# Compressing keys and values with the tokens as the stationary operand, in four column groups of TensorE

## The chip, the cores and the metric

One core of one Trainium2 chip runs the whole program. The metric is the device time of one launch in microseconds (us); the number for a kernel is the median of several launches.

## The reference, cut to what matters

The reference is a two-layer decoder over 256 tokens with a model width of 2048, all in float32. Nearly all of its arithmetic is large projections. Layer 0 has an attention mixer, and one branch of it attends to compressed keys and values. The compression is the only thing that the change touches:

```
def compress(kv, pe, w1, w2):                 # kv: 256 tokens, 2 groups, 128 dims
    ch = kv.reshape(b, s // 16, 16, h, d)     # 16 chunks of 16 positions
    lo = ch[:, :-1] + pe[:16]                 # 15 windows: first half
    hi = ch[:, 1:] + pe[16:]                  # and second half
    z = einsum('bnlhd,lde->bnhe', lo, w1[:16]) + einsum('bnlhd,lde->bnhe', hi, w1[16:])
    return einsum('bnhe,ef->bnhf', gelu(z), w2)
```

So for each of 32 positions l there is a product of (2 groups x 15 windows = 30 rows of 128 dims) with a 128x128 matrix w1[l], and the 32 products are added into z, which has 30 x 128 elements. This is done once for keys (kind 0) and once for values (kind 1): 64 products in all. Then come gelu and the product with w2.

## The kernel before, in words

The program is a stream of 512 KB slots of weights. For each slot SyncE loads `raw` from HBM (L453), ScalarE rounds it to `w_hi` (L557), VectorE forms `w_lo = raw - w_hi` (L808), and TensorE multiplies (L1348 to L1350): for each of two blocks of 128 tokens and each of two k-tiles three matmuls, hi x hi, hi x lo and lo x hi, each with 512 columns, so twelve matmuls a slot. There is a ring of four slots, so ScalarE and VectorE may be up to four slots ahead, and each frees or waits for a slot by a semaphore: ScalarE waits for `w_used` before it rounds slot t, that is, until TensorE is done with slot t - 4.

The work of the attention is laid between the slots by hand. Behind the twelve matmuls of slot t TensorE calls `attention(t)`; ScalarE and VectorE call their own `attention(t)` just before they split slot t + 4, since they are four ahead. What happens at which t is given by the constants on L208 to L215. Those that matter here:

- `AT_CZ` = 31: VectorE adds the position vectors to the two halves of the windows and writes `cz[kind]` (L1067).
- `AT_Z` = (32, 36): TensorE runs `compress(kind, part)` (L1397) behind slots 32 to 35 for keys and 36 to 39 for values, in four parts of 8 positions. In each call the stationary operand is w1[l] (128 x 128, float32) and the moving operand are the 30 window rows (L1405). All 32 add into the same 30 columns of one PSUM bank, `ps[:, EX + kind, 0:30]`, which then holds z with the 128 output dims on the partitions. The last one raises `z_done`.
- ScalarE applies gelu to it (L694) in its `attention(35)` and `attention(39)`, and writes `gz`.
- `AT_W2` = 41: TensorE multiplies `gz` with w2 (`compress_out`, L1414 and L1416). Then follow the scores of the compressed branch (L1424), their transposition (L1435) and their product with the values (L1445).

A float32 matmul of the program stands in the trace as two weight loads and two matmuls, one behind the other. The 64 products of the compression are 128 rows of each kind. The large projections use a type in which one matmul of the program is one load and one matmul in the trace.

GpSimd only writes constants at the start (L525 to L543).

Of the kernel before, what the change touches and what calls it, by code (L numbers as in the profile page):

```python
# [26 lines left out]
F32 = mybir.dt.float32  # L27
F32R = mybir.dt.float32r
BF16 = mybir.dt.bfloat16
ALU = mybir.AluOpType  # L30
ACT = mybir.ActivationFunctionType
AX_X = mybir.AxisListType.X

P = 128
NT = 2
S = NT * P
# [11 lines left out]
HD = 128  # L48
NCMP = 15
CSTR = 16  # L50
# [158 lines left out]
AT_SOFTPLUS, AT_LAM = 10, 12  # L209
AT_GATES = 28  # L210
AT_CZ, AT_Z, AT_W2, AT_CSCORE = 31, (32, 36), 41, 42
AT_CT = 45


# [17 lines left out]
def trunk(nc, x, p, g_mix, g_ffn, g_ple, g_final, w_in_attn, cmp_pe_k, cmp_w1_k, cmp_w2_k,  # L232
# [6 lines left out]
    with ctx:  # L239

        base = (nc.sbuf_base + 63) // 64 * 64
# [4 lines left out]
        def at(name, shape, dt, offset):  # L246
            return nc.alloc_sbuf_tensor_at(name, [P, *shape], dt, offset=offset)

        def put(name, shape, dt=F32):
# [13 lines left out]
        pT_off = top[0]  # L263
# [34 lines left out]
        w1 = [at("w1_k", [32, HD], F32, a_off + 16384),  # L298
              at("w1_v", [32, HD], F32, s_off + 28672)]
# [14 lines left out]
        sc_s = at("sc_s", [16, 16], F32, s_off + 56064)  # L314
        gz = at("gz", [2, 2 * NCMP + 2], F32, s_off + 57088)

        prob = at("prob", [2, CW], F32, pT_off)
        prob2 = at("prob2", [S], F32, pT_off + 4096)
        probT = at("probT", [2, 3 * P], F32, pT_off + 5120)
# [13 lines left out]
        ps = ctx.enter_context(nc.psum_tensor("ps", [P, 8, CW], F32))  # L333
        TP, EX = 4, 6

        def sem(name):
            return ctx.enter_context(nc.semaphore(name))
# [22 lines left out]
        map0_scored = sem("map0_scored")  # L360
        scored, softmin, expd, prob_ready = sem("scored"), sem("softmin"), sem("expd"), sem("prob_ready")
        pT_made, pT_ready, pv_done, o_done = sem("pT_made"), sem("pT_ready"), sem("pv_done"), sem("o_done")
        cz_ready, z_done, gelu_done, w2_done, kv_cmp = (sem("cz_ready"), sem("z_done"), sem("gelu_done"),
                                                        sem("w2_done"), sem("kv_cmp"))
        c_scored, c_shift, c_exp, c_prob = sem("c_scored"), sem("c_shift"), sem("c_exp"), sem("c_prob")
# [150 lines left out]
        def _(pool):  # L516
# [25 lines left out]
                                                 pattern=[[-CSTR, 16]], channel_multiplier=1))  # L542
            nc.gpsimd.memset(tiny[:], 0.0).then_inc(consts, 1)  # L543


        @block.scalar
        def _(act):
# [132 lines left out]
            def attention(t):  # L680

                if t == AT_SOFTPLUS:
                    act.wait_ge(sp_arg, 1)
                    nc.scalar.activation(sp_t[:, 1], sp_t[:, 0], ACT.Exp, scale=-1.0).then_inc(sp_exp, 1)
                if t == AT_LAM:
                    act.wait_ge(lam_dots, 1)
                    nc.scalar.activation(tiny[:, 2:4], tiny[:, 0:2], ACT.Exp).then_inc(lam_exps, 1)
                if t == AT_GATES:
                    act.wait_ge(turn_used, turn_no(named["gkvc"], 0, 1))
                    nc.scalar.activation(gates_sb[:], gates_sb[:], ACT.Sigmoid).then_inc(gates_ready, 1)  # L690
                if t - 3 in AT_Z:
                    kind = AT_Z.index(t - 3)
                    act.wait_ge(z_done, kind + 1)
                    nc.scalar.activation(gz[:, kind, 0:2 * NCMP], ps[:, EX + kind, 0:2 * NCMP],  # L694
                                         ACT.Gelu_apprx_tanh).then_inc(gelu_done, 1)
                if t == AT_CSCORE + 1:
                    act.wait_ge(c_shift, 1)
                    nc.scalar.activation(sc_s[:, :, 0:NCMP], sc_s[:, :, 0:NCMP], ACT.Exp, scale=HD ** -0.5
                                         ).then_inc(c_exp, 1)
                if AT_CT <= t < AT_CT + 4:  # L700
                    b = t - AT_CT
                    act.wait_ge(c_T, b + 1)
                    if b >= 2:
                        act.wait_ge(c_pv, b - 1)
                    nc.scalar.activation(pc_T[0:NCMP, b % 2],
                                         ps[0:NCMP, EX, :].rearrange("p (a t) -> p a t", a=4),
                                         ACT.Copy).then_inc(c_Tr, 1)
                if (u := unit_at(t, 2)) is not None:
                    act.wait_ge(pT_made, u + 1)
                    if u < 16:  # L710
                        if u >= 2:
                            act.wait_ge(pv_done, u - 1)
                        o, n = probT[:, u % 2], 3 * P
                    else:
                        hd, m = divmod(u - 16, NT)
                        o = probTd[:, hd, (0, P)[m]:(P, 3 * P)[m]]
                        n = P * (m + 1)
                    nc.scalar.activation(o, ps[:, TP + u % 2, 0:n], ACT.Copy).then_inc(pT_ready, 1)
                if (u := unit_at(t, 0)) is not None:
                    act.wait_ge(softmin, u + 1)  # L720
                    for n, cols in enumerate(unit_parts(u)):
                        pr = prob[:, u % 2, cols]
                        ins = nc.scalar.activation(pr, pr, ACT.Exp, scale=-1.0, bias=nmax[:, u % 2, n:n + 1],  # L723
                                                   accum_out=esum[:, u % 2, n:n + 1])
                    ins.then_inc(expd, 1)
                for grp, heads in heads_at(t - 1):
                    for hd in heads:
                        act.wait_ge(o_done, 16 + hd + 1)
                        for m in range(NT):
                            n = NT * hd + m  # L730
                            if n:
                                act.wait_ge(b_sq, n)
                            nc.scalar.activation(junk[:, 0:P], o_all[:, m, (HEADS + hd) * P:(HEADS + hd + 1) * P],
                                                 ACT.Square, accum_out=ssqb[:, m, hd:hd + 1]).then_inc(b_sq, 1)
                if t in AT_NORM:
                    g = AT_NORM.index(t)
                    act.wait_ge(b_ms, g + 1)
                    r4 = rstdb[:, :, 4 * g:4 * g + 4]
                    nc.scalar.activation(r4, r4, ACT.Sqrt).then_inc(b_rms, 1)
                for c in AT_OUT.get(t, ()):  # L740
                    turn_split(X["B"], 4 * c, named["out0"].turn0 - 8 + 2 * c,
                               lambda kt: gcol[:, kt:kt + 1])
# [536 lines left out]
        def _(pe):  # L1279
# [119 lines left out]
            def compress(kind, part):  # L1399

                pe.wait_ge(w1_in[kind], 16)
                pe.wait_ge(cz_ready, kind + 1)
                for l in range(8 * part, 8 * part + 8):
                    x30 = cz[kind][:, l // CSTR].rearrange("p g (n l) -> p g n l", l=CSTR)[:, :, :, l % CSTR]
                    ins = nc.tensor.matmul(ps[:, EX + kind, 0:2 * NCMP].rearrange("p (g n) -> p g n", g=2),  # L1405
                                           w1[kind][:, l], x30, start=(l == 0), stop=(l == 2 * CSTR - 1))
                if part == 3:
                    ins.then_inc(z_done, 1)

            def compress_out():  # L1410

# [104 lines left out]
            def attention(t):  # L1516

                for kind in range(2):
                    if AT_Z[kind] <= t < AT_Z[kind] + 4:
                        compress(kind, t - AT_Z[kind])  # L1520
                if t == AT_W2:
                    compress_out()
                if AT_CSCORE <= t < AT_CSCORE + NT:
                    compressed_scores(t - AT_CSCORE)
                if AT_CT + 1 <= t < AT_CT + 5:
                    compressed_value(t - AT_CT - 1)
                if AT_CT <= t < AT_CT + 4:
                    compressed_turn(t - AT_CT)
                if (u := unit_at(t, 0)) is not None:
                    score_unit(u, 0)  # L1530
                if (u := unit_at(t, 3)) is not None and u < 16:
                    value_unit(u)
                if (u := unit_at(t, 2)) is not None:
                    turn_unit(u)
                if (u := unit_at(t, 0)) is not None:
                    score_unit(u, 1)
                for grp, heads in heads_at(t):
                    for hd in heads:
                        value_unit(16 + hd)
                for c in AT_OUT.get(t, ()):  # L1540
                    if c >= 2:
                        pe.wait_ge(o_ready, c - 1)
                    pe.wait_ge(o_done, 16)
                    transpose4(lambda m, f: o_all[:, m, c * CW + f * P:c * CW + (f + 1) * P],
                               named["out0"].turn0 - 8 + 2 * c)
# [33 lines left out]
            for a in range(3):  # L1579
                ins = nc.tensor.transpose(ps[:, EX + 1, a * P:(a + 1) * P], vrow[:, a], ident[:])  # L1580
# [64 lines left out]
```

## Time and profile before

| | |
|---|---|
| median of 3 runs | 2412.03 us (2411.86 to 2412.25) |
| the profiled execution | 2410.8 us |
| its span in the trace | 2409.0 us |
| TensorE (PE) busy | 2388.3 us, 99% of the span |
| weight loads (PEld) busy | 1976.8 us, 82% |
| VectorE (DVE) busy | 1460.9 us, 61% |
| ScalarE (ACT) busy | 1136.6 us, 47% |
| GpSimd (POOL) busy | 3.2 us |
| HBM | 184 GB/s mean |
| granted TensorE clock, mean | 0.998 of full |

The span is the time from the first to the last instruction in the trace; the execution's own time lies 1.8 us above it. A row of a timeline gives the start, the duration and how many instructions it merges. A matmul's duration is its latency, which is longer than the distance to the next matmul, as they are pipelined: what a matmul costs the stream is the distance from its start to the next start.

### The profile page before, as it was taken

What the parts mean: (1) busy time and instruction counts of PE and PEld (TensorE: products, weight loads), DVE (VectorE), ACT (ScalarE), POOL (GpSimd) and SP (SyncE); (2) the same over time, 40 slices, a digit from 0 to 9 for tenths busy, and PEclk for the clock granted to TensorE, in tenths of its full rate; (3) what the DMA queues carried; (4) which work ended last, traced back from release to release, by engine and by line L of the source; (5) the groups of instructions that cost most, each with busy time, mean ns of one, the idle gap of its engine ahead of it and who ended that gap; (6) DMA issues with size and microseconds to landing.
All of it is one profiled execution on the core that took longest, in us unless ns stands there. A gap on an engine that the chain in (4) does not pass through costs nothing.

```text
span 2409.0 us, 29399 instructions
## 1 busy us (share of the span) xinstructions
PE 2388.3 (99%) x10934; PEld 1976.8 (82%) x10934; DVE 1460.9 (61%) x1964; ACT 1136.6 (47%) x1470; POOL 3.2 (0%) x17
## 2 busy tenths in 40 slices
PE   9999999999999999999999999999999999999998
PEld 8888778888888888888888888888888888888886
DVE  5545666567666676444566677557666676644455
ACT  5425555544444444444454575454444444444454
POOL 0000000000000000000000000000000000000000
PEclk9999999999999999999999999999999999999999
DMA  7744445666666666555557455666666666555564
GB/s 228 229 122 123 123 131 175 184 198 187 198 192 192 193 191 197 191 189 191 191 186 239 145 163 169 191 187 191 197 192 192 193 191 197 193 190 190 190 208 141
DMA packets 234330, 443.86 MB, mean 184 GB/s; under 512 B 16216, under 2 KB 21376, under 8 KB 234112
## 3 DMA queue, kind: packets, MB, share of 16 engines
q1 hardware_dynamic: 234192, 442.62, 60.0%
q8 instruction: 59, 0.97, 0.2%
q14 instruction: 31, 0.25, 0.0%
q10 hardware_dynamic: 48, 0.02, 0.0%
HBM read 440.49 MB, written 2.10 MB: 184 GB/s over the span
## 4 chain that ended last, share of the span: by engine, by line
PE 96%; DVE 2%; ACT 1%; DMA 1%; issue 0%; ACTq 0%; DVEq 0%
PE ps L1348 30%; PE ps L1350 30%; PE ps L1349 30%; PE ps L1302 1%; PE ps L1561 1%; PE ps L1474 1%; PE ps L1405 1%; DMA raw<-in_w_in_rec_dram 1%; DVE w_lo L808 1%; ACT w_hi L557 0%; PE ps L1486 0%; PE ps L1511 0%; ACT prob L723 0%; PE ps L1445 0%; PE ps L1512 0%
## 5 line engine op out<-in xcount | busy, mean ns | idle before, releaser
L808 DVE TENSOR_TENSOR w_lo<-raw,w_hi 128x1024 fp32r<-128x1024 f32 x820 | 998.8, 1220 | 864.0 <-ACT w_hi L557 859.2
L557 ACT ACTIVATE w_hi<-raw 128x1024 fp32r<-128x1024 f32 x820 | 862.3, 1055 | 1054.0 <-PE ps L1350 1028.0
L1348 PE MATMUL ps<-w_hi,xa_hi 128*128 128x512 f32 x1664 | 647.9, 389 | 0.0
L1350 PE MATMUL ps<-w_hi,xa_lo 128*128 128x512 f32 x1664 | 647.4, 389 | 0.0
L1349 PE MATMUL ps<-w_lo,xa_hi 128*128 128x512 f32 x1664 | 647.3, 389 | 0.0
L1350 PEld LDWEIGHTS ps<-w_hi,xa_lo 128*128 128x128 f32 x1664 | 312.4, 188 | 65.0
L1349 PEld LDWEIGHTS ps<-w_lo,xa_hi 128*128 128x128 f32 x1664 | 312.4, 188 | 64.6
L1348 PEld LDWEIGHTS ps<-w_hi,xa_hi 128*128 128x128 f32 x1664 | 312.4, 188 | 64.4
L1348 PE MATMUL ps<-w_hi,xb_hi 128*128 128x512 f32 x864 | 348.0, 403 | 4.3 <-DVE xb_lo L877 2.3
L1350 PE MATMUL ps<-w_hi,xb_lo 128*128 128x512 f32 x864 | 337.2, 390 | 0.0
L1349 PE MATMUL ps<-w_lo,xb_hi 128*128 128x512 f32 x864 | 336.5, 389 | 0.0
L1348 PE MATMUL ps<-w_hi,hid_hi 128*128 128x512 f32 x704 | 274.4, 390 | 0.0
L1350 PE MATMUL ps<-w_hi,hid_lo 128*128 128x512 f32 x704 | 274.0, 389 | 0.0
L1349 PE MATMUL ps<-w_lo,hid_hi 128*128 128x512 f32 x704 | 273.9, 389 | 0.0
L1348 PEld LDWEIGHTS ps<-w_hi,xb_hi 128*128 128x128 f32 x864 | 162.3, 188 | 40.7 <-issue 4.6
L1350 PEld LDWEIGHTS ps<-w_hi,xb_lo 128*128 128x128 f32 x864 | 162.2, 188 | 35.0
L1349 PEld LDWEIGHTS ps<-w_lo,xb_hi 128*128 128x128 f32 x864 | 162.5, 188 | 31.6
L891 DVE STREAM_TRANSPOSE sg<-stage 32x256 f32<-32x256 f32 x352 | 153.3, 436 | 5.7
L1350 PEld LDWEIGHTS ps<-w_hi,hid_lo 128*128 128x128 f32 x704 | 132.1, 188 | 27.5
L1349 PEld LDWEIGHTS ps<-w_lo,hid_hi 128*128 128x128 f32 x704 | 132.2, 188 | 27.2
L1348 PEld LDWEIGHTS ps<-w_hi,hid_hi 128*128 128x128 f32 x704 | 132.2, 188 | 27.2
L723 ACT ACTIVATE prob<-prob,nmax 128x128 f32<-128x128 f32 (+1 forms) x64 | 28.6, 448 | 56.3 <-DVE nmax L1120 56.3
(206 smaller groups left out, 1038.8 us busy)
## 6 DMA issues: line engine op xcount, KB each, us to landing
raw<-in_w_ffn_gate_dram SPq DMA_DIRECT2D x176, 512.0 KB, 4.4
raw<-in_w_ffn_up_dram SPq DMA_DIRECT2D x176, 512.0 KB, 4.3
raw<-in_w_ffn_down_dram SPq DMA_DIRECT2D x176, 512.0 KB, 4.0
raw<-in_w_in_attn_dram SPq DMA_DIRECT2D x88, 512.0 KB, 3.7
raw<-in_w_ple_gate_dram SPq DMA_DIRECT2D x64, 512.0 KB, 4.1
raw<-in_w_in_rec_dram SPq DMA_DIRECT2D x64, 512.0 KB, 4.1
raw<-in_w_out_attn_dram SPq DMA_DIRECT2D x32, 512.0 KB, 4.1
raw<-in_w_out_rec_dram SPq DMA_DIRECT2D x32, 512.0 KB, 4.2
```

The costliest lines, as they stand in the source:

```text
L557: nc.scalar.activation(w_hi[:, s, 0:n], raw[:, s, 0:n], ACT.Copy).then_inc(hi_ready, 1)
L723: ins = nc.scalar.activation(pr, pr, ACT.Exp, scale=-1.0, bias=nmax[:, u % 2, n:n + 1], accum_out=esum[:, u % 2, n:n + 1])
L808: nc.vector.tensor_tensor(w_lo[:, s, 0:n], raw[:, s, 0:n], w_hi[:, s, 0:n].bitcast(F32), ALU.subtract).then_inc(lo_ready, 1)
L891: ins = nc.vector.transpose(dst, src)
L1302: ins = nc.tensor.transpose(o, src(m, f), ident[:])
L1348: nc.tensor.matmul(o, xh[:, k, tok], w_hi[:, s, wk], start=(k == 0), stop=False)
L1349: nc.tensor.matmul(o, xh[:, k, tok], w_lo[:, s, wk], start=False, stop=False)
L1350: ins = nc.tensor.matmul(o, xl[:, k, tok], w_hi[:, s, wk], start=False, stop=(k == nkt - 1))
L1405: ins = nc.tensor.matmul(ps[:, EX + kind, 0:2 * NCMP].rearrange("p (g n) -> p g n", g=2), w1[kind][:, l], x30, start=(l == 0), stop=(l == ...
L1474: ins = nc.tensor.matmul(ps[:, EX, cols], q_t[:, m * P:(m + 1) * P], k_t[:, 0:(m + 1) * P], start=True, stop=True)
L1561: ins = nc.tensor.matmul(ps[:, EX + g, e * S:(e + 1) * S], lru_w[:, g, n, k, e * P:(e + 1) * P], xc[:, 2 * n + k], start=(k == 0), stop=(k ...
```

## The change

The two operands of the compression change places. The 30 window rows of position l become the stationary operand (128 x 30) and w1[l] becomes the moving operand (128 x 128, so 128 columns). The result of one product is then 30 partitions x 128 columns. Position l goes to the column group q = l mod 4 of the array, columns 32q to 32q + 29, and writes partitions 32q to 32q + 29 of the PSUM bank `EX + kind`. Each group adds up its own 8 positions. The parts are now two of 16 positions, behind slots 32 and 33 for keys and 36 and 37 for values.

Then ScalarE copies the four strips of 30 partitions to `z_q[kind]` in SBUF (its `attention(34)` and `attention(38)`), whose other rows GpSimd has set to zero at the start. TensorE adds and turns them by one float32 matmul behind slot 35 or 39: `z_q` (128 x 128) is the stationary operand, `sel` (128 x 30, four 32-row identity blocks one below the other, made by GpSimd at the start) the moving one. The result has the old form, in columns 256 to 285 of the same bank. ScalarE applies gelu in its `attention(36)` and `attention(40)`.

```
+AT_ZCOPY, AT_ZSUM = (34, 38), (35, 39)
+NQ = 4
...
+        z_q = at("z_q", [2, P], F32, pT_off)
+        sel = at("sel", [32], F32, pT_off + 1024)
...
+            nc.gpsimd.memset(z_q[:], 0.0).then_inc(z_clear, 1)
+            step(nc.gpsimd.memset(sel[:], 0.0))
+            for q in range(NQ - 1):
+                step(nc.gpsimd.affine_select(out=sel[:], in_=sel[:], compare_op=ALU.not_equal, fill=1.0,
+                                             base=-32 * q, pattern=[[-1, 32]], channel_multiplier=1))
+            nc.gpsimd.affine_select(out=sel[:], in_=sel[:], compare_op=ALU.not_equal, fill=1.0,
+                                    base=-32 * (NQ - 1), pattern=[[-1, 32]], channel_multiplier=1
+                                    ).then_inc(sel_ready, 1)
...
-                if t - 3 in AT_Z:
-                    kind = AT_Z.index(t - 3)
+                if t in AT_ZCOPY:
+                    kind = AT_ZCOPY.index(t)
+                    act.wait_ge(z_part, kind + 1)
+                    act.wait_ge(z_clear, 1)
+                    for q in range(NQ):
+                        rows = slice(32 * q, 32 * q + 2 * NCMP)
+                        ins = nc.scalar.activation(z_q[rows, kind], ps[rows, EX + kind, 0:HD], ACT.Copy)
+                    ins.then_inc(z_copied, 1)
+                if t - 1 in AT_ZSUM:
+                    kind = AT_ZSUM.index(t - 1)
                     act.wait_ge(z_done, kind + 1)
-                    nc.scalar.activation(gz[:, kind, 0:2 * NCMP], ps[:, EX + kind, 0:2 * NCMP],
+                    nc.scalar.activation(gz[:, kind, 0:2 * NCMP], ps[:, EX + kind, S:S + 2 * NCMP],
                                          ACT.Gelu_apprx_tanh).then_inc(gelu_done, 1)
...
-                for l in range(8 * part, 8 * part + 8):
+                for l in range(16 * part, 16 * part + 16):
                     x30 = cz[kind][:, l // CSTR].rearrange("p g (n l) -> p g n l", l=CSTR)[:, :, :, l % CSTR]
-                    ins = nc.tensor.matmul(ps[:, EX + kind, 0:2 * NCMP].rearrange("p (g n) -> p g n", g=2),
-                                           w1[kind][:, l], x30, start=(l == 0), stop=(l == 2 * CSTR - 1))
-                if part == 3:
-                    ins.then_inc(z_done, 1)
+                    q = l % NQ
+                    ins = nc.tensor.matmul(ps[32 * q:32 * q + 2 * NCMP, EX + kind, 0:HD], x30, w1[kind][:, l],
+                                           start=(l < NQ), stop=(l >= 2 * CSTR - NQ))
+                if part == 1:
+                    ins.then_inc(z_part, 1)
+
+            def compress_sum(kind):
+
+                pe.wait_ge(sel_ready, 1)
+                pe.wait_ge(z_copied, kind + 1)
+                nc.tensor.matmul(ps[:, EX + kind, S:S + 2 * NCMP], z_q[:, kind], sel[:, 0:2 * NCMP],
+                                 start=True, stop=True).then_inc(z_done, 1)
...
-                    if AT_Z[kind] <= t < AT_Z[kind] + 4:
+                    if AT_Z[kind] <= t < AT_Z[kind] + 2:
                         compress(kind, t - AT_Z[kind])
+                    if t == AT_ZSUM[kind]:
+                        compress_sum(kind)
```

## Rows read from the trace of the kernel before

**Rows 1.** The page: busy us (share of the span) and instructions of each engine.
```profile
PE 2388.3 (99%) x10934; PEld 1976.8 (82%) x10934; DVE 1460.9 (61%) x1964; ACT 1136.6 (47%) x1470; POOL 3.2 (0%) x17
```
**Rows 2.** The page: the chain of waits, shares by engine.
```profile
PE 96%; DVE 2%; ACT 1%; DMA 1%; issue 0%; ACTq 0%; DVEq 0%
```
**Rows 3.** Busy time by stretch, 98 to 142 us: window, length, engines, clock, DMA.
```profile
98.00:142.00 44.00, 44.00 (x266) 38.63 (x265) 18.85 (x28) 12.80 (x14) 0.00 (x0) 1.00 0.43 122
```
**Rows 4.** Line L1405: durations ns min/median/max, first and last start, forms.
```profile
L1405 PEld LDWEIGHTS ps<-cz_k,w_k x64: 186/192/192, 100.9 to 116.3; 128*128 128x128 f32 x64
L1405 PE MATMUL ps<-cz_v,w_v x64: 212/279/280, 119.3 to 134.9; 128*128 128x30 f32 x64
```
**Rows 5.** The chain in order of time, 98 to 142 us: start, us, what.
```profile
101.24 1.71 PE ps L1405 x16
102.95 0.31 PE ps L1348
103.25 0.23 PE ps L1349
...
133.45 1.71 PE ps L1405 x16
135.16 0.31 PE ps L1348
```
**Rows 6.** Timeline of TensorE, 100 to 103.1 us: start, us, instruction.
```profile
99.71 0.39 PE L1348 MATMUL ps<-w_hi,xb_hi 128*128 128x512 f32 x1
...
100.85 0.39 PE L1350 MATMUL ps<-w_hi,xb_lo 128*128 128x512 f32 x1
101.08 1.87 PE L1405 MATMUL ps<-cz_k,w_k 128*128 128x30 f32 x16
102.78 0.47 PE L1348 MATMUL ps<-w_hi,xb_hi 128*128 128x512 f32 x1
103.09 0.39 PE L1349 MATMUL ps<-w_lo,xb_hi 128*128 128x512 f32 x1
```
**Rows 7.** Timeline of TensorE, 157.0 to 158.9 us: small stationary operand.
```profile
157.21 1.05 PE L1435 MATMUL ps<-ident,sc_s 128*15 128x128 f32 x8 [1.01 <-DVE sc_s L1090]
158.18 0.50 PE L1348 MATMUL ps<-w_hi,xb_hi 128*128 128x512 f32 x1
158.52 0.40 PE L1349 MATMUL ps<-w_lo,xb_hi 128*128 128x512 f32 x1
```
**Rows 8.** Timeline of weight loads, 157.0 to 158.9 us.
```profile
157.21 0.77 PEld L1435 LDWEIGHTS ps<-ident,sc_s 128*15 128x15 f32 x8 [1.43 <-DVE sc_s L1090]
158.18 0.19 PEld L1348 LDWEIGHTS ps<-w_hi,xb_hi 128*128 128x128 f32 x1 [0.21 <-issue]
158.29 0.19 PEld L1349 LDWEIGHTS ps<-w_lo,xb_hi 128*128 128x128 f32 x1
```
**Rows 9.** The same, 157.2 to 157.32 us alone: the first two loads.
```profile
157.21 0.11 PEld L1435 LDWEIGHTS ps<-ident,sc_s 128*15 128x15 f32 x2 [1.43 <-DVE sc_s L1090]
```
**Rows 10.** Timeline of TensorE, 160.7 to 162.5 us.
```profile
160.81 0.39 PE L1350 MATMUL ps<-w_hi,xb_lo 128*128 128x512 f32 x1
161.13 1.15 PE L1445 MATMUL ps<-vc,pc_T 15*128 15x128 f32 x8
```
**Rows 11.** Line L1435: durations ns min/median/max, first and last start, forms.
```profile
L1435 PEld LDWEIGHTS ps<-ident,sc_s x32: 91/96/96, 157.2 to 173.4; 128*15 128x15 f32 x32
L1435 PE MATMUL ps<-ident,sc_s x32: 272/273/282, 157.2 to 173.5; 128*15 128x128 f32 x32
```
**Rows 12.** Timeline of ScalarE, 98 to 142 us.
```profile
110.44 1.06 ACT L557 ACTIVATE w_hi<-raw 128x1024 fp32r<-128x1024 f32 x1 [3.50 <-PE ps L1350]
111.51 1.28 ACT L694 ACT_TABLE_LOAD   x1
116.61 0.20 ACT L694 ACTIVATE gz<-ps 128x30 f32<-128x30 f32 x1 [3.81 <-PE ps L1405]
...
124.03 1.06 ACT L557 ACTIVATE w_hi<-raw 128x1024 fp32r<-128x1024 f32 x1 [3.46 <-PE ps L1350]
```
**Rows 13.** Groups by line and shape: busy us, mean ns, idle before.
```profile
L718 ACT ACTIVATE probTd<-ps 128x128 f32<-128x128 f32 x8 | 2.2, 276 | 4.5 <-PE ps L1486 4.5
```
**Rows 14.** Timeline of GpSimd, 0 to 20 us.
```profile
4.25 0.47 POOL L540 TENSOR_SCALAR_AFFINE_SELECT validc<-validc 128x16 f32<-128x16 f32 x2
4.78 0.11 POOL L543 MEMSET tiny<- 128x16 f32 x1
```
**Rows 15.** Timeline of VectorE, 0 to 9.5 us.
```profile
9.09 0.88 DVE L877 SCALAR_TENSOR_TENSOR xb_lo<-ps,vecT,xb_hi 128x256 fp32r<-128x256 f32 x2 [5.40 <-ACT xb_hi L598]
```

More of the change, by code:

```diff
@@ L362, in trunk @@
         pT_made, pT_ready, pv_done, o_done = sem("pT_made"), sem("pT_ready"), sem("pv_done"), sem("o_done")
+        sel_ready, z_clear, z_part, z_copied = (sem("sel_ready"), sem("z_clear"), sem("z_part"), sem("z_copied"))
         cz_ready, z_done, gelu_done, w2_done, kv_cmp = (sem("cz_ready"), sem("z_done"), sem("gelu_done"),
```

## The prediction

> **What bounds the kernel now.** The page comes first: TensorE is busy for 99% of the span [rows 1], and 96% of the chain of waits is TensorE [rows 2]. The busy time of the stretch that holds the compression shows the same there: 44.00 us of TensorE in 44.00 us, while VectorE has 18.85 and ScalarE 12.80, at a granted clock of 1.00, the 2.4 GHz level [rows 3]. So in this stretch only one thing counts: the distance between the start of one matmul and the next on TensorE. A microsecond taken out of this stream comes off the end, and one put in is added to it, as long as the other engines keep their distance.
>
> What the compression costs now is read from two ordinary matmuls around one part of it. From L1350 at 100.85 to L1349 at 103.09 are 2.24 us; two ordinary steps of 0.228 lie in that (99.71 to 100.85 are five of them), so the part costs 1.79 us [rows 6]. The chain shows the same: a piece of 1.71 and 0.08 above the ordinary 0.23 at the matmul behind it, and it has eight such pieces of 1.71, the first and the last of which are shown [rows 5]. In all 8 x 1.79 = 14.3 us, 0.59% of the span. That is the most that could be won. A part has 16 pairs of load and matmul, so a pair costs 0.112 us. The matmul has only 30 columns; the weights have 128 [rows 4]. So it is the loading of 128 columns, twice for each float32 product, that sets the pace.
>
> **What the swap does to a pair.** The nearest row to the new pair is L1435: a float32 stationary operand of 15 columns and a moving one of 128 columns over 128 rows. Its eight loads spread over 0.77 - 0.10 = 0.67 us [rows 8, 11], and the first two of them are only 0.11 - 0.095 = 0.015 apart [rows 9], so the other six steps are 0.109 each. The load has become short, but the matmul has become long: a pair of the swapped form takes 0.109 where the old takes 0.112. The swap by itself thus gives next to nothing (128 x 0.003 = 0.4 us). All of the gain must come from groups that work beside each other, which no row of this trace shows: all eight of L1435 go to the same group of columns.
>
> **How much can lie side by side.** The two pairs of one float32 product go to the same group, one right behind the other, and the second can't stream before the first has. Matmuls start in the order of the program in every row here. So the most natural picture is: both pairs of position l take 2 x 0.109 in their group; the first pair of position l + 1, in the next group, may run beside the second pair of l; its own second pair waits again. Each position then moves the stream on by one step of about 0.109 and not by two, so the overlap is a factor of two, not four. To this comes the load ahead of the first pair of the new group. In L1435 each next load starts behind the start of the matmul ahead of it and never earlier; if that holds across groups, the load of 30 columns lies open. 15 columns took 0.015 [rows 9] (the second load waits for the first) and 128 take 0.112, so 30 take about 0.026. The two ends for a position are 0.109 (load hidden) and 0.135 (load open). I take 0.135, as it is what the order in these rows gives.
>
> The Trainium skill speaks against the change here: "TensorE: Matmul & The Clock Gate", Part 3, section "The mechanism", says that a weight load is drawn ahead of running matmuls only when it aims at another group of rows, and that matmuls keep strict order. All four groups here use all 128 rows, so by that rule the load lies open. No run here shows it yet; by the opposite end the result would be 1.4 us better, as worked out below.
>
> **What a part costs in the new form.** Into and out of the narrow form TensorE must be emptied. Behind L1435 the last matmul starts at 157.21 + 1.05 - 0.27 = 157.99 and L1349 at 158.52 [rows 7, 11]: 0.53, where 0.109 + 0.228 would do, so leaving costs 0.20 (the next load starts at 158.18 [rows 8], 0.19 behind the last matmul's start and so about 0.09 late, and then its 128 columns lie open, 0.11). For entering, the row is L1445: 0.32 from L1350 to it and not 0.23 [rows 10], so 0.09, and with the first load of 0.026, 0.12. L1445 has few rows and not few columns, so this is a bound from a neighbour; it can hardly be below 0 or above the 0.20 of leaving, which is 0.1 us either way for each of four parts.
>
> "TensorEngine Tiling (Array Packing)", section "Key Properties" of the Trainium skill, says that a change of the tiling mode drains the engine, while a change of tile in the same mode does not. The trace agrees with the first half by the 0.09 us. The second half isn't tested by it.
>
> There are now four parts of 16 positions: 15 x 0.135 = 2.02 for all but the last position, 0.22 for the two pairs of the last, 0.12 in, 0.20 out: 2.56 us a part, 10.2 for the four. The two new matmuls that add the groups have a stationary operand of 128 columns and 30 moving columns, which is exactly the old pair: two pairs each, 4 x 0.112 = 0.45 us. Sum: 10.7 us, against 14.3 before: **3.7 us less**. With hidden loads a part costs 15 x 0.109 + 0.54 = 2.18, the sum is 9.2, and the gain 5.1 us.
>
> **What else is added, at nothing.** ScalarE gets eight copies of 30 partitions x 128. The nearest row, 128 x 128 out of PSUM, takes 0.276 [rows 13], so 1.1 us for each kind. In this stretch ScalarE sits idle 3.5 us a slot until TensorE gives back a slot of the ring [rows 12]. The copies stand ahead of the split of slot 38 or 42, which waits for TensorE to finish slot 34 or 38; the compress part they wait for is behind slot 33 or 37, so they start and end before ScalarE could have split anyway. TensorE asks for them behind slot 35 or 39, two slots of 12 x 0.228 = 2.7 us later: 5.5 us for 1.1 us of work. If that cover were gone, it would cost 1.1 us twice. VectorE queues behind ScalarE's split of the same slot and has even more room [rows 3]. The gelu moves one slot later, which takes away its waits ahead of a split [rows 12]; it has its result one slot ahead of `compress_out` at 41, some 2.7 us for 0.2 us of work, and its table load of 1.28 us moves with it into ScalarE's idle time. The semaphores `sel_ready` and `z_clear` are raised at the start. GpSimd has six more small instructions there: behind 4.89 [rows 14] two memsets and four selects at some 0.24 to 0.27, till about 6.6, and VectorE's next real work begins at 9.09 [rows 15], so they don't meet. No DMA is moved. Parts now end two slots earlier for each kind, but w1 and `cz` are needed at the same slots as before (32 and 36), so no load comes due earlier than by the few us that were saved.
>
> **The rivals.**
> - *No overlap at all.* Nothing in the trace shows two groups at once. Then a part is 32 x 0.109 + 0.32 = 3.81, four are 15.2, with the sums 15.7: 1.4 us **more**, 2413.4 us. For it: matmuls start in order and pipelined at exactly the streaming rate in every row. Against: the hardware keeps groups of 32 columns apart, as the cost of entering and leaving shows, and this makes sense mainly if they can work apart.
> - *Full overlap by four.* Should the second pair of a position wait in its group without holding up the queue, four groups run at once: 32 pairs / 4 x 0.109 = 0.87, and with 0.11 for the tail and 0.32 for in and out 1.30 a part; 5.2 + 0.45 = 5.7, a gain of 8.7 us, 2403.3 us. Against it: every matmul here starts only when the one ahead in its group has streamed, and order holds.
> - *A stop at each change of group.* If going from group q to q + 1 empties the engine as entering does, then 15 changes a part cost 0.09 + 0.026 each: 60 x 0.116 = 7.0 on top of the serial 1.4, so 8.4 us more, 2420.4 us. It decides as soon as a change costs more than about 0.1 us. For it: leaving L1445 for L1435 costs 0.09 on each side. Against: there the shape of the tile changes, here only its place.
>
> By the Trainium skill's page on tiling, section "Key Properties", different tiles load and multiply in parallel; this is the rule of the rival with four, and with it the overlap would be limited by nothing else. No run here shows it so far.
>
> **How the numbers follow.** The chances: factor two 0.58, full overlap 0.15, none 0.21, a stop at each change 0.06. The likeliest gives 3.7 us less. Against the profiled execution that is a span of 2405.3 for 2409.0 and 2407.1 for its 2410.8; the median of the runs shown is 1.2 above that execution, so the forecast is 2412.03 - 3.7 = 2408.3 us. Its own range is 2406.9 to 2409.0. The whole range runs from 2404.0, which cuts off most of the full overlap, to 2413.8, which takes in the case with none. A measurement here can tell about 0.2%, which is 4.8 us, so the line for faster is at 2407.2. Full overlap is beyond it, and so is the best end of the factor of two (hidden loads), to which I give 0.17 of its 0.58: faster 0.32. The rest of it and the case with no overlap are within: 0.62. Slower is the stop at each change: 0.06.
>
> **What would show it.** In the changed trace, the starts of the matmuls of one part on TensorE: pairs of steps, one near 0.109 and one near 0.00 to 0.03, for the factor of two; all 0.109 for none; three short ones and one long for four. The steps between two weight loads at a change of group tell open from hidden. The ordinary matmul ahead of a part to the second behind it should be 2.56 + 0.46 = 3.0 us apart. The sums should cost 0.22 each, with no idle TensorE ahead of them; an idle time there would show that the copies came late. ScalarE's copies should be near 0.28 each. I am wrong if a part costs more than 3.5 us or less than 2.1, or if the time saved in this stretch is not found at the end.

## The result and the profile after

The changed kernel takes 2403.73 us (median of 7 runs, 2402.19 to 2404.48), the kernel before 2412.03 us (median of 7, 2411.59 to 2415.03). The ratio is 0.9962, with a 95% interval of 0.9951 to 0.9972. The forecast was 2408.3 us, and its range of 2404.0 to 2413.8 us ended just above the result. The forecast gain was 3.7 us; the measured one is 8.3 us, close to what the rival with full overlap gave (8.7 us).

The page of the changed kernel, its span and its busy times (against [rows 1]):

```profile
span 2402.4 us, 29425 instructions
PE 2379.0 (99%) x10938; PEld 1965.3 (82%) x10938; DVE 1460.5 (61%) x1964; ACT 1138.5 (47%) x1478; POOL 4.3 (0%) x23
```

TensorE has four instructions more (the two sums) and is busy 9.3 us less.

The chain of waits of the changed kernel in order of time, 96 to 142 us (start, us, what), where L1428 is the compression, L1324 a transposition by float32 matmuls, and L1370 to L1372 are the large matmuls (before: L1405, L1302 and L1348 to L1350):

```profile
99.46 0.87 PE ps L1324 x8
100.33 0.23 PE ps L1370
...
103.08 1.04 PE ps L1428 x32
104.12 0.43 PE ps L1370
...
120.73 1.04 PE ps L1428 x32
121.77 0.42 PE ps L1370
...
127.45 0.44 PE ps L1324 x4
128.03 0.31 PE ps L1370
```

There are four pieces of 1.04 with 32 pairs each, and behind each an L1370 that is 0.20 above its 0.23. So a part of 16 positions costs 1.24 us; before, 8 positions were 1.71 + 0.08 = 1.79 us [rows 5]. From the start of the first part to the slot behind the last piece of compression were 135.16 - 101.24 = 33.92 us before [rows 5]; now they are 128.03 - 103.08 = 24.95. That is 8.97 us less in this stretch, and by parts: 8 x 1.79 less 4 x 1.24 less 0.45 for the two sums is 8.9. The granted clock of the stretch from 98 to 142 us is 1.00, as before.

How a part looks from within is seen in the timeline of TensorE, first cut to 103.00 to 103.05 us, then in full (start, us, instruction):

```profile
102.69 0.39 PE L1372 MATMUL ps<-w_hi,xb_lo 128*128 128x512 f32 x1
103.01 0.34 PE L1428 MATMUL ps<-w_k,cz_k 128*30 128x128 f32 x4
...
103.01 1.11 PE L1428 MATMUL ps<-w_k,cz_k 128*30 128x128 f32 x32
104.05 0.50 PE L1370 MATMUL ps<-w_hi,xb_hi 128*128 128x512 f32 x1
104.39 0.39 PE L1371 MATMUL ps<-w_lo,xb_hi 128*128 128x512 f32 x1
```

Four matmuls start in the first 0.05 us. All 32 start within 1.11 - 0.27 = 0.84 us, which is 7 steps of 0.11 and a little; one behind the other would need 31 steps, 3.4 us. A product runs as two passes, each a load and a matmul. The second can't start with the first: in the run with one group, below, the passes follow one another, 3.83 us a part. So the four of the first 0.05 us are the first passes of four products: three of them have overtaken second passes that stand ahead of them in the program.

The weight loads of the same stretch, cut to 103.10 to 103.16 us:

```profile
103.01 0.21 PEld L1428 LDWEIGHTS ps<-w_k,cz_k 128*30 128x30 f32 x8 [0.35 <-issue]
```

Eight loads have started before the fifth matmul does: two for each of the four groups, those of the pass that runs and those of the next.

Not all of the 8.97 us is found in the two spans: they differ by 6.6. The changed kernel's first part starts 1.84 us later (103.08 against 101.24). About half of that is at the very start. The chain of the changed kernel, 0 to 5 us, and that of the kernel before under it:

```profile
0.81 3.24 DMA gmix<-in_g_mix_dram
```

```profile
0.81 2.24 DMA gmix<-in_g_mix_dram
```

This load is ScalarE's first work and no part of the change. Over the profiles of all kernels here it took 2.23 or 2.24 us three times (the kernel before, the run with two groups and the run with two positions in a row) and 2.97 to 3.45 in the others. The GpSimd work at the start is the same in all but the kernel before, so it does not decide this. Most of the other half is one wait of TensorE near 59 us, which the kernel before does not have (the waits of TensorE, 0 to 70 us):

```profile
PE ps L1360 <- DVE w_lo L830: 0.7, 1, 0.7
```

It goes back to a small load that landed late, and the change edits nothing there. From the end of the stretch to the end of the span the changed kernel takes 2274.37 us and the kernel before 2273.84; the six variants below that can be read at the same slot take 2273.84 to 2275.04. So parts outside the compression differ by a microsecond from one profile to the next. That these same parts make up the 2 us by which runs of one kernel differ is likely but not shown, since each kernel has one profile. I read the experiments from the stretch of the compression, not from one run's time.

### The profile page after: what moved, and what is told of

Same layout as the page of the kernel before. It is cut to its first block, busy times and chain, and to the rows that moved or that the text cites. A ratio compares the mean times of both kernels' runs of the same rounds, so it can differ in the third digit from the quotient of the medians.

```text
span 2402.4 us, 29425 instructions
## 1 busy us (share of the span) xinstructions
PE 2379.0 (99%) x10938; PEld 1965.3 (82%) x10938; DVE 1460.5 (61%) x1964; ACT 1138.5 (47%) x1478; POOL 4.3 (0%) x23
## 4 chain that ended last, share of the span: by engine, by line
PE 96%; DVE 1%; DMA 1%; ACT 1%; SPq 1%; issue 0%; ACTq 0%; DVEq 0%
PE ps L1370 30%; PE ps L1372 30%; PE ps L1371 30%; PE ps L1324 1%; PE ps L1593 1%; PE ps L1504 1%; DMA raw<-in_w_in_rec_dram 1%; ACT w_hi L571 0%; DVE w_lo L830 0%; PE ps L1516 0%; SPq L485 0%; PE ps L1541 0%; PE ps L1543 0%; PE ps L1542 0%; ACT junk L630 0%
## 5 line engine op out<-in xcount | busy, mean ns | idle before, releaser
L1370 PE MATMUL ps<-w_hi,xa_hi 128*128 128x512 f32 x1664 | 647.9, 389 | 0.0
L1372 PE MATMUL ps<-w_hi,xa_lo 128*128 128x512 f32 x1664 | 647.4, 389 | 0.0
L1372 PEld LDWEIGHTS ps<-w_hi,xa_lo 128*128 128x128 f32 x1664 | 312.3, 188 | 64.7
L1370 PEld LDWEIGHTS ps<-w_hi,xa_hi 128*128 128x128 f32 x1664 | 312.3, 188 | 64.6
L1370 PE MATMUL ps<-w_hi,xb_hi 128*128 128x512 f32 x864 | 347.9, 403 | 5.0 <-DVE xb_lo L899 2.3
L1372 PE MATMUL ps<-w_hi,xb_lo 128*128 128x512 f32 x864 | 337.2, 390 | 0.0
L1370 PE MATMUL ps<-w_hi,hid_hi 128*128 128x512 f32 x704 | 274.4, 390 | 0.0
L1372 PE MATMUL ps<-w_hi,hid_lo 128*128 128x512 f32 x704 | 274.0, 389 | 0.0
L1370 PEld LDWEIGHTS ps<-w_hi,xb_hi 128*128 128x128 f32 x864 | 162.3, 188 | 42.3 <-issue 5.2
L1372 PEld LDWEIGHTS ps<-w_hi,xb_lo 128*128 128x128 f32 x864 | 162.2, 188 | 34.9
L1371 PEld LDWEIGHTS ps<-w_lo,xb_hi 128*128 128x128 f32 x864 | 162.5, 188 | 31.7
L1372 PEld LDWEIGHTS ps<-w_hi,hid_lo 128*128 128x128 f32 x704 | 132.1, 188 | 27.5
L1370 PEld LDWEIGHTS ps<-w_hi,hid_hi 128*128 128x128 f32 x704 | 132.1, 188 | 27.2
```

The source lines that it names most:

```text
L1370: nc.tensor.matmul(o, xh[:, k, tok], w_hi[:, s, wk], start=(k == 0), stop=False)
L1371: nc.tensor.matmul(o, xh[:, k, tok], w_lo[:, s, wk], start=False, stop=False)
L1372: ins = nc.tensor.matmul(o, xl[:, k, tok], w_hi[:, s, wk], start=False, stop=(k == nkt - 1))
```

## The experiments

Each is an edit of the changed kernel. "A part costs" means the distance from the ordinary matmul ahead of it to the second one behind it, less two ordinary steps. The kernel before was measured again beside the experiments: 2412.62 us (median of 13) beside the first four and 2413.28 us (median of 9) beside the last four. Ratios are to these.

**Does the swap by itself give anything, or do the groups?**

```
-                    q = l % NQ
+                    q = 0
```

with start and stop at the first and last position of the group, and one strip copied.

> All 32 positions of a kind go to column group 0; the other three strips of z_q stay zero and only one strip is copied. Otherwise as the changed kernel. Theory A (groups stream beside each other, and a matmul that waits for its own group does not hold up the matmuls behind it that go to another group): with one group nothing can overlap, so a part is 32 steps of 0.109 plus what a part costs above its steps now (1.24 - 8 x 0.109 = 0.37), 3.86 us; four parts and two sums are 15.9 us against 14.2 before, so 1.7 us slower than the kernel before, 10.5 us slower than the changed kernel. Theory B (the gain comes from the swap of the operands, whose short weight loads let pairs follow faster in this form, and the groups matter little): a part stays near 1.24 us and the time near 2403.7 us.

The chain of this kernel, 100 to 112 us:

```profile
101.69 3.63 PE ps L1432 x32
...
108.29 3.63 PE ps L1432 x32
```

A part costs 3.63 + 0.20 = 3.83 us, where 3.86 was expected. The time is 2413.07 us (median of 10), the ratio to the kernel before 1.0005 (0.9995 to 1.0015): no difference that can be told, within which the expected 1.7 us lie. The parts tell more: 4 x 3.83 and 0.45 for the sums are 15.8 us against 14.3 before, so 1.4 us more. (The expectation had 15.9 and 14.2, from a misreading that is set right under the sums below.) So the swap alone brings nothing; theory B falls. All of the gain is overlap.

**Two groups.** `q = l % 2`, two strips copied.

> Positions alternate between two column groups (l mod 2), two strips are copied. Theory A: 16 steps of 0.109 plus 0.37, 2.11 us a part. Theory C (matmuls start strictly in the order of the program, but the two passes of one product somehow stream at the same time, so that a product costs one step and not two): with two groups a part would be 32 passes / 4 as now, about 1.24 us, or with four groups no better than with two.

The chain, 100 to 112 us, as in the next two runs (100 to 114 us in the second of them):

```profile
100.98 1.90 PE ps L1432 x32
...
105.82 1.89 PE ps L1432 x32
```

A part costs 2.10 us, by theory A 2.11. Theory C falls, which had 1.24 here. The parts with one, two and four groups cost 3.83, 2.10 and 1.24: 32, 16 and 8 steps of 0.109, and 0.34 to 0.37 around them. This kernel and the next two were executed once each, in 2405.02, 2402.33 and 2409.57 us, and the one with three in a row in 2407.03 us. One execution can be off by 2 us, so the parts are what counts.

**How far does a waiting pass let others by?** `q = (l // 2) % 4`.

> Four groups, but two positions in a row go to the same group (l // 2 mod 4), so four passes of one group stand one behind the other. Theory A with a long look ahead (a pass that waits does not hold up those behind it): 8 steps, 1.24 us a part as now. Strict order with overlap only where the group changes: of 32 steps seven are saved, 25 x 0.109 + 0.37 = 3.1 us. Theory D (the engine looks ahead over one product only, as it needs to for l mod 4): something between, near 16 steps, 2.1 us.

```profile
101.23 1.10 PE ps L1432 x32
...
105.29 1.10 PE ps L1432 x32
```

1.30 us a part. The same kernel's timeline, 101.1 to 101.22 us, has four starts at the front:

```profile
101.16 0.37 PE L1432 MATMUL ps<-w_k,cz_k 128*30 128x128 f32 x4
```

Strict order (3.1) and a look ahead over one product only (2.1) fall. The long look ahead had 1.24; the 0.06 more is too little for either of the others.

**Four in a row.** `q = (l // 4) % 4`.

> Four groups, four positions in a row go to the same group (l // 4 mod 4), eight passes of one group one behind the other. Theory A with a look ahead of the whole part: 8 steps, 1.24 us. Strict order with overlap only at the changes: 29 steps, 3.5 us. A look ahead that ends after a few passes: between these, and longer than the run with two positions in a row.

```profile
102.41 2.48 PE ps L1432 x32
...
107.85 2.48 PE ps L1432 x32
```

2.69 us a part: here it ends. The timeline of TensorE of this kernel, cut off at 102.80 and at 102.84 us:

```profile
102.34 0.65 PE L1432 MATMUL ps<-w_k,cz_k 128*30 128x128 f32 x4
...
102.34 0.81 PE L1432 MATMUL ps<-w_k,cz_k 128*30 128x128 f32 x6
```

Up to 102.80 there are only the first four of group 0, one behind the other; within the next 0.04 us two start at once. So the first pass of the second group starts 0.49 us behind the first matmul of the part, together with the fifth pass of the first group. Of that group's eight passes, then, one runs and three wait. The third group starts likewise with the fifth pass of the second, at 0.98, and the fourth at 1.47. In the run with two in a row, at most three of a group wait ahead of the next group, and all four groups start within 0.04 us, with nine waiting in all. From this came theory E: the limit is three waiting passes for each group, and not a number for the whole queue.

**A test of that limit.** `q = (l // 3) % 4`.

> Four groups, three positions in a row go to the same group (l // 3 mod 4). Theory E, read from the starts in the run with four positions in a row: each group keeps up to three waiting passes of its own; only a fourth holds up the whole queue. Then the next group's first pass starts when the third of the six passes starts, 0.26 us after the group's first: starts of the five changes at 0.26, 0.53, 0.79, 1.06, 1.33, the last pass of the second run of group 0 at 1.60; with 0.40 about it 2.0 us a part. Theory F (one window over all waiting passes, whatever their group): 16 positions with runs of two went through it with nine passes waiting, so runs of three, where six passes of one group stand ahead, would start all groups but the fourth at once, and a part would take about 12 steps, 1.7 us or less.

The chain, 102 to 110 us:

```profile
102.37 1.89 PE ps L1432 x30
...
107.21 1.68 PE ps L1432 x32
```

The chain merges 30 matmuls in the first piece; the timeline has all 32. The part costs 1.89 + 0.20 = 2.09 us, where E gave 2.0 and F at most 1.7, so F falls. The starts of the groups read in the trace are 0.27, 0.54 and 0.82 us behind the first matmul, where 0.26, 0.53 and 0.79 were expected. The second part (1.88 us) begins in the middle of a run of three, which the expectation had left out. If each group is given room for three waiting passes, a step of 0.109 and 0.16 for its first, the last pass of a part should start 0.84, 0.86, 1.64 and 2.29 us behind the first for runs of one to four; measured were 0.84, 0.90, 1.69 and 2.28. With room for two it would be 1.32 for runs of two, with room for four 1.97 for runs of four. So three it is. What is left of the misses, 0.05 for runs of three and more in the second part of that run (by the model its last pass starts at 1.38, measured 1.48), has a likely cause: a group that had run dry and then gets new work pays the 0.16 for its first step again. With this the model gives 1.69 and 1.49 for the two parts of that run, and 1.69 and 1.48 were measured. It was fitted afterwards, and no run tests it by itself.

**What a part costs around its steps.** All 32 positions of a kind in one part, behind slot 33 or 37:

```
-                for l in range(16 * part, 16 * part + 16):
+                for l in range(2 * CSTR):
...
-                    if AT_Z[kind] <= t < AT_Z[kind] + 2:
-                        compress(kind, t - AT_Z[kind])
+                    if t == AT_Z[kind] + 1:
+                        compress(kind, 0)
```

> All 32 positions of a kind behind slot 33 (keys) and 37 (values), l mod 4 as in the changed kernel: two parts and not four. If entering, leaving and the open first load are the 0.37 that a part costs above its steps, a part is 16 x 0.109 + 0.37 = 2.11 us, both 4.2 against 4.95, so 0.7 us less. If the 0.37 grows with the number of positions, the two cost as much as the four.

The timeline of TensorE, 104 to 107.5 us, at its end:

```profile
104.66 1.98 PE L1428 MATMUL ps<-w_k,cz_k 128*30 128x128 f32 x64
106.57 0.50 PE L1370 MATMUL ps<-w_hi,xb_hi 128*128 128x512 f32 x1
106.91 0.40 PE L1371 MATMUL ps<-w_lo,xb_hi 128*128 128x512 f32 x1
```

A part costs 2.11 us, as expected, so the 0.37 is paid for each part and not for each position. It was executed once, in 2402.76 us, which is inside the runs of the changed kernel; the saving of 0.7 is read from the parts.

**All 64 in one part.** Both kinds behind slot 37, eight copies, then both sums behind slot 39:

```
-AT_ZCOPY, AT_ZSUM = (34, 38), (35, 39)
+AT_ZCOPY, AT_ZSUM = (38, 38), (39, 39)
...
-                    if AT_Z[kind] <= t < AT_Z[kind] + 2:
-                        compress(kind, t - AT_Z[kind])
+                    if t == AT_Z[1] + 1:
+                        compress(kind, 0)
```

> All 64 positions of both kinds behind slot 37 in one part; ScalarE copies all eight strips in its attention(38), both sums behind slot 39, both gelus in attention(40). One part is 32 x 0.109 + 0.37 = 3.86 us against 4.95 of the four, so 1.1 us less than the changed kernel, if the copies (8 x 0.28 = 2.2 us) still end before TensorE is through with slot 39; about 2402.6 us, 9.9 us less than before (ratio 0.9959). The other way: the sums stand waiting for the copies, which the trace would show as idle TensorE ahead of them.

The timeline of TensorE, 116 to 120.5 us, of this kernel:

```profile
116.28 1.98 PE L1426 MATMUL ps<-w_k,cz_k 128*30 128x128 f32 x64
118.08 1.93 PE L1426 MATMUL ps<-w_v,cz_v 128*30 128x128 f32 x64
119.94 0.50 PE L1368 MATMUL ps<-w_hi,xb_hi 128*128 128x512 f32 x1
```

The part costs 3.86 us. ScalarE copies the keys' strips while the values are still being multiplied (118.33 to 119.44), and the sums don't wait. The time is 2403.30 us (median of 5, 2402.28 to 2404.52), the ratio 0.9956 (0.9943 to 0.9970), which overlaps with that of the changed kernel: the 1.1 us is plain in the trace and can't be told in the time.

**Do other products overlap as well?** On top of the last, the four float32 products of each block of `compressed_turn`:

```
-                    ins = nc.tensor.matmul(ps[0:NCMP, EX, a * P:(a + 1) * P], sc_s[:, 4 * b + a, 0:NCMP],
+                    ins = nc.tensor.matmul(ps[32 * a:32 * a + NCMP, EX, a * P:(a + 1) * P], sc_s[:, 4 * b + a, 0:NCMP],
...
-                    nc.scalar.activation(pc_T[0:NCMP, b % 2],
-                                         ps[0:NCMP, EX, :].rearrange("p (a t) -> p a t", a=4),
-                                         ACT.Copy).then_inc(c_Tr, 1)
+                    for a in range(4):
+                        ins = nc.scalar.activation(pc_T[0:NCMP, b % 2, a],
+                                                   ps[32 * a:32 * a + NCMP, EX, a * P:(a + 1) * P], ACT.Copy)
+                    ins.then_inc(c_Tr, 1)
```

> As the run with both kinds in one part, and also the transposition of the compressed scores (four float32 products with 15 stationary columns a block, four blocks): product a goes to column group a, and ScalarE copies the four strips one by one instead of all at once. If any independent products in different groups overlap as those of the compression do, a block of 8 steps of 0.109 becomes 2, 0.65 us less, 2.6 us for the four: about 2400.0 us (ratio 0.9949). If the overlap needs accumulation or equal shape, nothing changes. The other way: ScalarE's four copies (1.1 us and not 0.59) come late for the product with the values, one slot of 2.7 us behind, which then waits.

The timeline of TensorE, 147 to 148.7 us, against [rows 7]:

```profile
147.43 0.41 PE L1464 MATMUL ps<-ident,sc_s 128*15 128x128 f32 x8 [1.02 <-DVE sc_s L1111]
147.77 0.50 PE L1369 MATMUL ps<-w_hi,xb_hi 128*128 128x512 f32 x1
```

Eight matmuls took 1.05 and now take 0.41; there are four such blocks, 4 x 0.64 = 2.6 us. The four copies do not hold up TensorE. The time is 2399.77 us (median of 5, 2399.63 to 2400.70), the ratio 0.9944 (0.9930 to 0.9957). This is the fastest version. It is 3.5 us below the version with both kinds in one part, measured beside it, and no run of the one reaches into those of the other; the blocks account for 2.6 of the 3.5. So overlap needs neither accumulation nor 30 columns: these products have 15 and share no result.

## Why the prediction was right or wrong

- *What bounds the kernel*: right. TensorE's stream alone counts. The 8.9 us that the parts give show as 8.97 in their stretch, and 8.3 in the median of the whole.
- *The cost before*: right, 14.3 us, with 1.79 for each of the eight parts. The eighth stands behind four transpositions, which cost 0.11 each as everywhere; without them it is 1.79 too.
- *The swap by itself gives nothing*: right, shown by the run with one group.
- *How much can lie side by side*: **this is the step that failed.** I took it that matmuls start in the order of the program across groups, so that the second pass of a product holds up the next product, and got a step of 0.135 for a position. The rows that I read it from all go to one group [rows 7, 11]; they can't show whether a waiting pass blocks another group. The runs with runs of one to four positions show that up to three passes of a group wait without blocking, so a position costs 8 x 0.109 / 16 = 0.055 and not 0.135. The sum was 10.7 and measured are 5.4 (4 x 1.24 + 0.45). Of the 5.3 us between them the positions make 5.5 (4 x 15 x 0.135 + 4 x 0.22 = 9.0 against 4 x 0.87 = 3.5); the terms around them, 0.05 a part too low, take back 0.2. A part cost 1.24 us, below the 2.1 that the prediction had named as a sign of being wrong.
- *The open load*: wrong in the same way. Eight loads start ahead of the fifth matmul, and the steps are 0.109 and not 0.135. The rule of the Trainium skill ("TensorE: Matmul & The Clock Gate", Part 3, "The mechanism"), that only another group of rows lets a load be drawn ahead and that matmuls keep strict order, does not hold here: loads and matmuls to other groups of columns on the same rows overtake a waiting one (eight loads ahead of the fifth matmul, and four first passes within 0.05 us). The rule of the Trainium skill's "TensorEngine Tiling (Array Packing)", "Key Properties", that tiles load and multiply side by side, agrees with the runs: 3.83, 2.10 and 1.24 us a part for one, two and four groups.
- *Entering and leaving*: right for the most part. From L1372 at 102.69 to 103.01 are 0.32, as at L1445, so 0.09. Leaving costs 0.20. What lies open at the start is more than the 0.026 I gave: the second pass of each group starts 0.16 behind the first and not 0.11, so 0.05. That gives 0.34, and 0.37 with the few hundredths by which the four groups start one behind another.
- *The sums*: right, 0.22 each. The second stands behind four transpositions, and the two together cost 0.67. Eight transpositions with no sum behind them cost 0.87, and the large matmul behind them keeps its ordinary 0.23, so four are 0.44 and 0.23 is left for the sum. The expectation of the first run took the second sum and the eighth part of the kernel before for 0.11 cheaper, which these rows contradict.
- *The copies*: right. They take 0.27 each, and TensorE has no wait in the stretch from 98 to 142 us.
- *GpSimd*: right. Its last instruction ends at 6.63 us, ahead of VectorE's first real work.
- *The rivals*: the rival with full overlap has the mechanism and nearly the number (1.30 a part forecast, 1.24 measured), and it had a chance of 0.15. What I held against it, that order holds, was an assumption carried over from one group to four. The range cut full overlap off at 2404.0 though its own time, 2403.3, was worked out beside it. The rival with no overlap would have been right for one group: 3.81 a part forecast, 3.83 measured.

## What to carry to other kernels

Small float32 products whose stationary operand has up to 32 columns (30 and 15 in these runs) can be sent to the four groups of columns, and run four at a time; products that share no result gain as much as those that do. Deal them out in turns (l mod 4), so that a group with three passes waiting does not hold up work for the others, and gather many of them in one place between wide matmuls, since each such place costs 0.37 us besides its steps. When the trace holds no row of two things side by side, the bound from serial rows is only one end: give both ends real weight.

## What the runs showed of the hardware

- A group of columns keeps three waiting passes of its own; the fourth holds up all that stand behind it (the next group starts 0.49 us behind the first with eight passes in a row, 0.27 with six, 0.01 with four).
- Weight loads of 30 columns for four groups start about 0.007 us apart, so the load, too, runs in several groups at once.
- The four groups slow each other by nothing that can be measured: a step is 0.109 us with one group and with four.
